# Attention units: the causal mask added by a matmul, the maximum taken by a plain reduction, the exponential read from PSUM, heads split one by one

## The diff under test

- The causal mask is no longer added by VectorE from a 512-wide strip. A third matmul of each unit, bf16, multiplies the identity by a 128 x 128 tile of 0 and -1e30 into the last 128 columns of the scores.
- VectorE takes the negated maximum by a plain reduction of the score bank and writes no copy. The exponential reads the score bank; TensorE may write that bank again after the exponential, not after the maximum.
- Each head is split into high and low part by itself (64 partitions, 32 times) instead of two heads together (128 partitions, 16 times). The half that is copied out of the accumulation bank now lies in `head_sum`.
- `pcs` has two buffers, and a wait for the mask before the first swap of rotary halves is gone.

```diff
@@ -86,7 +86,9 @@
         wl = sb("wl", [P, R, KB, P], F32R)
         work = sb("work", [P, 5 * SEQ])
         ident = sb("ident", [P, P])
-        seen = sb("seen", [P, SEQ], BF16)
+        identb = sb("identb", [P, P], BF16)
+        causal = sb("causal", [P, P])
+        causalb = sb("causalb", [P, P], BF16)
         cmask = sb("cmask", [P, QT, 2, CS])
         vec_nat = sb("vec_nat", [4, P])
         pe_nat = sb("pe_nat", [LP, P])
...
@@ -328,9 +330,6 @@
                 src = tmpf if k == 0 else qf[n // 4 % 2][:, k - 2, :]
                 q = HD // 2
                 sp.wait_ge(s_pf, n + 1)
-                if not rn:
-
-                    sp.wait_ge(s_cst, 3)
                 if rn:
 
                     sp.wait_ge(s_r2, rn)
...
@@ -674,9 +673,11 @@
             def unit_exp(u, i):
 
                 act.wait_ge(s_nm, u + 1)
+                if u >= 3:
+                    act.wait_ge(s_pt, u - 2)
                 n, b = (i + 1) * P, u % 4
-                nc.scalar.activation(prob[:, u % 3, 0:n], prob[:, u % 3, 0:n], ACT.Exp,
-                                     bias=negmax[:, b:b + 1], scale=-1.0, accum_out=psumrow[:, b:b + 1]).then_inc(s_ex, 1)
+                nc.scalar.activation(prob[:, u % 3, 0:n], ps[:, BS + u % 2, 0:n], ACT.Exp,
+                                     bias=negmax[:, b:b + 1], accum_out=psumrow[:, b:b + 1]).then_inc(s_ex, 1)
 
             def unit_hi(u, i):
                 act.wait_ge(s_pt, u + 1)
...
@@ -688,16 +689,12 @@
             def head_copy(n, pairs, bank):
 
                 act.wait_ge(s_pv, pairs)
-                if n:
-
-                    act.wait_ge(s_os, n)
-                x = extra if n < HEADS else swapped[0:HD, :]
-                nc.scalar.activation(x[:, :], ps[HD:P, bank, :], ACT.Copy).then_inc(s_ob, 1)
-
-            def heads_hi(n, o):
-
-                act.wait_ge(s_os, 2 * n + 2)
-                nc.scalar.activation(o[:, n % KB, :], head_sum, ACT.Copy).then_inc(s_oh, 1)
+                nc.scalar.activation(head_sum[0:HD, :], ps[HD:P, bank, :], ACT.Copy).then_inc(s_ob, 1)
+
+            def head_hi(n, o):
+
+                act.wait_ge(s_os, n + 1)
+                nc.scalar.activation(o[n % 2 * HD:(n % 2 + 1) * HD, n % HEADS // 2, :], head_sum[HD:P, :], ACT.Copy).then_inc(s_oh, 1)
 
             def cmp_exp(H):
                 act.wait_ge(s_cdf, H + 1)
...
@@ -739,21 +736,18 @@
                     if u % 16 == 1:
 
                         act.wait_ge(s_ct, u // 16 + 1)
-                        if u >= 16:
-
-                            act.wait_ge(s_pv, 8 * (u // 16) - 1)
-                        nc.scalar.activation(pcs[0:2 * CS, :], ps[0:2 * CS, BX, :], ACT.Copy).then_inc(s_cc, 1)
+                        nc.scalar.activation(pcs[0:2 * CS, u // 16 % 2, :], ps[0:2 * CS, BX, :], ACT.Copy).then_inc(s_cc, 1)
                     if w == 2 and u > 8:
                         head_copy(u // 8 - 1, 4 * (u // 8), BO + (u // 8 - 1) % 2)
-                    if u % 16 == 4 and u > 8:
-                        heads_hi(u // 16 - 1, oh)
+                    if w == 4 and u > 8:
+                        head_hi(u // 8 - 1, oh)
                     if turned and w == (5 if item[1] == 1 else 3):
                         item_hi(*item)
                     if u // 8 < NSA_ITEMS - 2 and w == 4:
                         c = 4 + 4 * (g + 1) + v // 8
                         hi(c + 2, (c + 2) % R)
             head_copy(HEADS - 1, 4 * HEADS, BO + 1)
-            heads_hi(KB - 1, oh)
+            head_hi(HEADS - 1, oh)
 
             def load_table(func):
 
...
@@ -888,10 +882,12 @@
                     if v == 0 and not first:
                         fox_value_hi(par, GROUPS + pair + 1, U // 2 - 4)
                     n = HEADS + 2 * pair
+                    if v == 0 and not first:
+                        head_hi(n - 2, oh2)
                     if v == 2 and not first:
                         head_copy(n - 1, U // 2, BO + 1)
                     if v == 4 and not first:
-                        heads_hi(KB + pair - 1, oh2)
+                        head_hi(n - 1, oh2)
                     if v == 6:
                         head_copy(n, U // 2 + 2, BO)
                     if more and v in (1, 3, 5):
...
@@ -914,8 +910,9 @@
             for pair in range(1, 7):
                 fox_stages(pair)
             fox_stages(7, more=False)
+            head_hi(2 * HEADS - 2, oh2)
             head_copy(2 * HEADS - 1, (NSA_UNITS + FOX_UNITS) // 2, BO + 1)
-            heads_hi(2 * KB - 1, oh2)
+            head_hi(2 * HEADS - 1, oh2)
 
             out_act(C_WO1)
             ln_act(2, C_UP1, (0, 2, 4, 6), ACT.Gelu_apprx_tanh)
...
@@ -1040,6 +1037,9 @@
             item_steps(2)
             conv_turn(1)
 
+            def mask(bank, i, stop=True):
+                return nc.tensor.matmul(ps[:, bank, i * P:(i + 1) * P], identb[:, :], causalb[:, :], start=False, stop=stop)
+
             def nsa_scores(u):
                 g, v = u // 32, u % 32
                 h, i, br = v // 8, v % 4, v % 8 // 4
...
@@ -1050,11 +1050,11 @@
                     if h == 0:
                         pe.wait_ge(s_sw[par], 32 * (g // 2 + 1))
                 if u >= 2:
-                    pe.wait_ge(s_nm, u - 1)
+                    pe.wait_ge(s_ex, u - 1)
                 n, b = (i + 1) * P, BS + u % 2
                 for part in range(2):
-                    last = nc.tensor.matmul(ps[:, b, 0:n], qs[par][:, h, i * P:n], (ks, kw)[br][par][:, part, 0:n], start=part == 0, stop=part == 1)
-                last.then_inc(s_sc, 1)
+                    nc.tensor.matmul(ps[:, b, 0:n], qs[par][:, h, i * P:n], (ks, kw)[br][par][:, part, 0:n], start=part == 0, stop=False)
+                mask(b, i).then_inc(s_sc, 1)
 
             def bank_free(H):
 
...
@@ -1114,7 +1114,7 @@
                 if p % 4 == 1:
                     pe.wait_ge(s_cl, H // 2 + 1)
                     for part in range(2):
-                        nc.tensor.matmul(ps[0:HD, bank, :], vcs[:, part, H % 2, g, :], pcs[:, :], start=False, stop=False)
+                        nc.tensor.matmul(ps[0:HD, bank, :], vcs[:, part, H % 2, g, :], pcs[:, H // 2 % 2, :], start=False, stop=False)
 
             def down_half(c, k, m, h, src_h, src_l, at, start, stop):
                 hi_w, lo_w = (w[:, c % R, :, :].rearrange("p k c -> p (k c)")[:, h * 512:(h + 1) * 512] for w in (wh, wl))
...
@@ -1125,9 +1125,10 @@
 
                 if not h:
                     pe.wait_ge(s_wl, c0 + k + 1)
-                pe.wait_ge(s_ol, heads // 2 + k + 1)
+                pe.wait_ge(s_ol, heads + 2 * k + 2)
                 down_half(c0 + k, k, 0, h, oh, ol, OUT_AT, k == 0, False)
 
+            pe.wait_ge(s_cst, 4)
             pe.wait_ge(s_cmpr, 1)
             cmp_scores(0)
             item_steps(3)
...
@@ -1240,10 +1241,10 @@
 
                 def bank_ready(m):
                     if m == QT - 1:
-                        pe.wait_ge(s_ol, heads // 2)
+                        pe.wait_ge(s_ol, heads)
 
                 def block_ready(k):
-                    pe.wait_ge(s_ol, heads // 2 - KB + k + 1)
+                    pe.wait_ge(s_ol, heads - HEADS + 2 * k + 2)
 
                 down_pe(c0, KB, n, oh, ol, OUT_AT, range(1, QT), bank_ready, block_ready, (0, 2), range(1, QT))
 
...
@@ -1303,10 +1304,11 @@
                     pe.wait_ge(s_bl[par], rows_landed)
                 if v == 4:
                     pe.wait_ge(s_plb, pair + 1)
-                pe.wait_ge(s_nm, u - 1)
+                pe.wait_ge(s_ex, u - 1)
                 n, b = (i + 1) * P, BS + v % 2
                 nc.tensor.matmul(ps[:, b, 0:n], fqs[par][:, h, i * P:n], fkd[par][:, h, 0, 0:n], start=True, stop=False)
-                nc.tensor.matmul(ps[:, b, 0:n], fqb[par][:, h, i * P:n], fkd[par][:, h, 1, 0:n], start=False, stop=True).then_inc(s_sc, 1)
+                nc.tensor.matmul(ps[:, b, 0:n], fqb[par][:, h, i * P:n], fkd[par][:, h, 1, 0:n], start=False, stop=False)
+                mask(b, i).then_inc(s_sc, 1)
 
             def fox_pv(p):
                 pair, h, q = (p - NSA_UNITS // 2) // 4, p % 4 // 2, p % 2
...
@@ -1414,7 +1417,7 @@
             nc.vector.reciprocal(gate[:, :, :], gate[:, :, :]).then_inc(s_ge, 1)
             for n in range(2):
                 dve.wait_ge(s_ld[1 + n], 16)
-            nc.vector.tensor_copy(seen[:, :], swapped).then_inc(s_cst, 1)
+            nc.vector.tensor_copy(causalb[:, :], causal[:, :]).then_inc(s_cst, 1)
             cmp_blocks(1)
 
             def conv_copy(l):
...
@@ -1444,12 +1447,7 @@
 
             def unit_max(u, i):
                 dve.wait_ge(s_sc, u + 1)
-                if u >= 3:
-
-                    dve.wait_ge(s_pt, u - 2)
-                n = (i + 1) * P
-                nc.vector.tensor_tensor_reduce(out=prob[:, u % 3, 0:n], in0=ps[:, BS + u % 2, 0:n], in1=seen[:, SEQ - n:SEQ], scale=-1.0, scalar=3e38,
```

(39 more changed lines are left out.)

## The program it belongs to

```python
s_s = jnp.einsum('bgrqd,bgqkd->bgrqk', qr, k_sel).astype(jnp.float32) * scale
p_s = masked_softmax(s_s, (pos <= t[:, None])[:, :, None])
s_w = jnp.einsum('bgrqd,bgkd->bgrqk', qr, k_band).astype(jnp.float32) * scale
p_w = masked_softmax(s_w, win_mask)
return gc[..., 0:1] * o_c + gc[..., 1:2] * o_s + gc[..., 2:3] * o_w
...
logits = jnp.einsum('bhqd,bhkd->bhqk', q[:, :, s0:s1], k[:, :, :s1]).astype(jnp.float32) * scale
logits = logits + cum[:, :, s0:s1, None] - cum[:, :, None, :s1]
p = masked_softmax(logits, causal)
outs.append(jnp.einsum('bhqk,bhkd->bhqd', p.astype(v.dtype), v[:, :, :s1]))
...
x = layer_norm(ALPHA * x + y, ln1_g[i], ln1_b[i])
f = conv_ffn(x, ffn_w_up[i], ffn_conv_w[i], ffn_conv_b[i], ffn_w_down[i])
x = layer_norm(ALPHA * x + f, ln2_g[i], ln2_b[i])
```

## Where the time went without the edit

| | |
|---|---|
| time, median of 3 (lowest, highest) | 1398.04 us (1397.12, 1401.29) |
| the profiled execution: its time, its span | 1398.04 us, 1396.3 us |
| mean granted clock of TensorE | 0.991 |
| TensorE busy (PE) | 1334.5 us, 96% |
| TensorE weight loads (PEld) | 1109.4 us, 79% |
| VectorE (DVE) | 676.2 us, 48% |
| ScalarE (ACT) | 661.7 us, 47% |
| GpSimd (POOL) | 614.9 us, 44% |

### Its profile

How to read it: one execution, slowest core, us unless ns; L and a number is a source line. 1 busy time by engine, 2 the same in 40 slices (tenths; PEclk the granted TensorE clock), 3 DMA queues, 4 the chain that set the end, 5 groups by cost and what they waited for, 6 DMA issues and landing times.

```text
span 1396.3 us, 19827 instructions
## 1 busy us (share of the span) xinstructions
PE 1334.5 (96%) x6858; PEld 1109.4 (79%) x6858; DVE 676.2 (48%) x1487; ACT 661.7 (47%) x1233; POOL 614.9 (44%) x406
## 2 busy tenths in 40 slices
PE   8979999979999999999999999998999999999997
PEld 6868787867888888888888778887788888888886
DVE  3347777775644443440018666768374444341006
ACT  4347777765244444442113766767234444443120
POOL 2257767763434444444434222222235444444441
PEclk9999999999999999999999999999999999999999
DMA  9432221112323333334233321212423333334321
GB/s 292 106 76 54 48 74 48 53 50 96 90 86 111 90 92 103 94 102 136 91 91 93 83 63 47 77 62 76 151 66 116 104 92 90 105 92 134 97 70 61
DMA packets 170239, 127.79 MB, mean 92 GB/s; under 512 B 24033, under 2 KB 155733, under 8 KB 170165
## 3 DMA queue, kind: packets, MB, share of 16 engines
q1 hardware_dynamic: 170164, 126.83, 31.1%
HBM read 117.17 MB, written 4.39 MB: 87 GB/s over the span
## 4 chain that ended last, share of the span: by engine, by line
PE 76%; DVE 11%; issue 4%; POOL 3%; ACT 3%; DMA 1%; SPq 1%; POOLq 0%; DVEq 0%; ACTq 0%
PE ps L930 15%; PE ps L932 14%; PE ps L931 14%; PE ps L1184 7%; PE ps L1186 7%; PE ps L1183 7%; PE ps L1089 2%; DVE xt L1609 2%; PE ps L1103 2%; POOL qs L508 1%; DVE ptl L1469 1%; PE ps L1056 1%; DVE prob L1451 1%; DVE xt L1599 1%; DVE stats L1603 1%
## 5 line engine op out<-in xcount | busy, mean ns | idle before, releaser
L467 POOL TENSOR_TENSOR wl<-raw,wh 128x1024 fp32r<-128x1024 f32 x178 | 432.0, 2429 | 660.6 <-ACT wh L586 660.5
L930 PE MATMUL ps<-xh,wh 128*128 128x512 f32 x968 | 381.9, 395 | 0.7 <-ACT qf L660 0.7
L932 PE MATMUL ps<-xh,wl 128*128 128x512 f32 x968 | 378.4, 391 | 0.0
L931 PE MATMUL ps<-xl,wh 128*128 128x512 f32 x968 | 377.7, 390 | 0.0
L586 ACT ACTIVATE wh<-raw 128x1024 fp32r<-128x1024 f32 x192 | 201.7, 1051 | 200.3 <-PE ps L1186 190.8
L932 PEld LDWEIGHTS ps<-xh,wl 128*128 128x128 f32 x968 | 181.8, 188 | 38.6
L930 PEld LDWEIGHTS ps<-xh,wh 128*128 128x128 f32 x968 | 182.1, 188 | 36.3 <-ACT qf L660 1.9
L931 PEld LDWEIGHTS ps<-xl,wh 128*128 128x128 f32 x968 | 182.3, 188 | 34.1
L1630 DVE SCALAR_TENSOR_TENSOR work<-ps,conv,work 128x511 f32<-128x511 f32 x88 | 66.0, 750 | 221.4 <-ACT work L813 156.2
L1184 PE MATMUL ps<-wl,gh 128*128 128x512 f32 x352 | 139.6, 396 | 0.0
L678 ACT ACTIVATE prob<-prob,negmax 128x128 f32<-128x128 f32 x192 | 107.4, 559 | 67.0 <-DVE negmax L1451 65.0
(11 more groups left out here) (198 smaller groups left out, 1993.4 us busy)
## 6 DMA issues: line engine op xcount, KB each, us to landing
raw<-in_ffn_w_up SPq DMA_DIRECT2D x88, 512.0 KB, 3.8
raw<-in_ffn_w_down SPq DMA_DIRECT2D x44, 512.0 KB, 3.5
raw<-in_fox_w_in SPq DMA_DIRECT2D x24, 512.0 KB, 4.1
raw<-in_nsa_w_in SPq DMA_DIRECT2D x12, 512.0 KB, 5.0
xt<-in_x SPq DMA_DIRECT2D x8, 512.0 KB, 5.1
raw<-in_nsa_w_in SPq DMA_DIRECT2D x16, 256.0 KB, 3.9
raw<-in_nsa_w_o SPq DMA_DIRECT2D x8, 512.0 KB, 3.9
raw<-in_fox_w_o SPq DMA_DIRECT2D x8, 512.0 KB, 3.5
```

The lines of the kernel that those rows point to most:

```text
L467: nc.gpsimd.tensor_tensor(wl[:, slot, :, :], raw[:, slot, :, :], wh[:, slot, :, :].bitcast(F32), ALU.subtract).then_inc(s_wl, 1)
L930: nc.tensor.matmul(o, ah, bh, start=start, stop=False)
L931: nc.tensor.matmul(o, ah, bl, start=False, stop=False)
L932: return nc.tensor.matmul(o, al, bh, start=False, stop=stop)
```

## Expected

TensorE was taken to set the pace in both attention stages, busy about 38 of 40 us. Mask matmuls adding 9 to 15 us, less some 4 us of VectorE relief, gave plus 5 to 11 us: 1405 us, range 1390 to 1417.

## On the chip

New time over old: 1.0117, so slower.

The changed kernel took 1415.39 us (median of 4; 1414.56 to 1416.51) against 1398.37 us before. The ratio of the two is 1.0117 with a 95% interval of 1.01 to 1.0135: 17 us slower, where 7 us were forecast. The profiled execution has a span of 1414.0 us at a mean granted clock of 0.99.

What follows compares the result with a forecast made beforehand.

Steps and rivals of the forecast that it cites:

- the direction: Whole kernel: slower, at 1405 us, with chances of 0.56 slower, 0.17 within 0.3% and 0.27 faster.
- VectorE as a sum of relief: VectorE: 16 us off for accumulator reads, 11 us back for head splits; some 4 us gained where TensorE waits.
- the maximum itself gets no shorter: VectorE's main pass in each unit: taken as no shorter; only the accumulator read, 0.081 us a unit, goes.
- The matmul term: TensorE, 192 units: 0.055 to 0.095 us each, 11 to 18 us; 9 to 15 us stay on the path.
- Score banks held until the exponential: Score banks: held longer, but released over 1 us before TensorE comes back to the bank.
- ScalarE's additional high parts: ScalarE: about 10 us more for the additional high parts of heads, off the path.
- The other side: VectorE queues cause TensorE's waits; relief removes a good half of 26 us, masks fill the rest: about 1386 us; faster 0.27.

## Afterwards

### Why the direction was right and the size was wrong

**The main cause.** Two things of similar weight made the kernel 17 us slower. The 192 added matmuls take TensorE's time in stages that TensorE bounds: with nothing but a zero matmul of the same size added to each unit, the old kernel went from 1398.4 to 1406.2 us, and with the whole unit's part of the change (mask matmul, plain maximum, exponential from the bank, heads still split two together) to 1407.9 us. And the split of the heads one by one holds VectorE and GpSimd up ahead of steps that TensorE waits for: as the only change it took the old kernel from 1397.3 to 1409.4 us (the executions spread over 5 us; in the profiled one, 1405.8 us, the two stages were 7.8 us longer), and the changed kernel without its masks was still at 1406.5 us. Taken singly, the medians make 7.8 to 9.5 us for the matmuls and 7.5 to 12 us for the splits.

**The step that failed: VectorE as a sum of relief.** The prediction took 16 us off VectorE for the accumulator read that goes away, gave 11 us back for 16 more splits of 0.7 us each, and booked some 4 us gained on the path, as 34 waits times 0.1 us. Both terms were wrong, and so was the sign: in place of 4 us gained there were 7.5 to 12 us lost. The sum didn't follow from its own terms either: 34 times the 0.081 us of one read is 2.8 us, and with the splits taken off (5 us left in 192 units, 0.03 us each) it is 1 us.

- The accumulator read had cost next to nothing. In the old kernel it overlaps what comes next, as VectorE's timeline shows:

```profile
970.56 0.56 DVE L1451 CUSTOM_DVE_ANT_0 prob<-ps,seen 128x384 f32<-128x384 f32 x1
971.04 0.08 DVE L1451 DVE_READ_ACCUMULATOR2_ANT negmax<- 128x1 f32 x1
971.04 0.16 DVE L1458 RECIPROCAL rinv<-psumrow 128x1 f32<-128x1 f32 x1
```

  Read and inverse start together, at 971.04 us, 0.48 us after the maximum. Where an instruction stands directly behind the maximum, it starts 0.48 us (384 keys) and 0.61 us (512 keys) after it in the old kernel and 0.47 and 0.59 to 0.60 us in the changed one, in the median: 0.01 us less, not 0.08. That the maximum itself gets no shorter was assumed rightly: 0.482 us a unit against 0.483 us. VectorE's step of the unit gained almost nothing from the change.
- The splits cost 30 us, not 11 us: 41.7 us for 32 of them against 11.6 us for 16. Undisturbed one takes 0.68 us, over 64 partitions as over 128, so twice as many are 22 us. The rest comes where they now run beside GpSimd's low parts, and then VectorE's instruction ends some 0.55 us after GpSimd's: six took 2.76 us, each behind a low part of weights of 2.39 us, and six 1.65 to 1.67 us, each behind a low part of keys or queries of 1.52 to 1.55 us. The Trainium skill has this rule in "SBUF — State Buffer", section "Who interferes with whom": a VectorE instruction with two SBUF inputs contends with a GpSimd instruction that reads SBUF. The trace agrees: the split reads two SBUF operands and took up to 2.76 us, while the units' low parts, which read one operand from PSUM, stayed at 0.68 us for 512 elements.
- What counts is not that sum but the place. In the second stage the six long splits of 2.76 us cost nothing as long as TensorE has projection products to run: against the kernel with the unit's part alone, the start of a unit's scores drifted by less than 0.2 us in 59 units. All of the loss there, 4.4 us, came where no projection is left. Half of it lies in the last pair of heads: a split stretched GpSimd's low part of the weights from 2.40 to 2.75 us, the steps behind it came late, and VectorE's scaling of 128 keys met GpSimd's next low part and took 1.90 us in place of 0.29. Of the rest, 1.4 us are the final wait for a unit's low part that stood behind a split, 2.08 us in place of 0.71 in the kernel with the unit's part alone; the last 0.9 us come behind that wait and stay open.
- In the first stage the loss comes in steps of 0.3 to 0.6 us, each shortly after a split among the compressed branch's steps. The split stretches GpSimd's next scaling (0.98 us in place of 0.66), for which TensorE waits, and makes VectorE's next maxima late.
- With only the place of these splits changed, the changed kernel went from 1415.4 to 1409.1 us, TensorE's waits for GpSimd's probabilities in the first stage from 8.7 to 6.1 us, and the wait of 2.08 us became 0.71 us. That run changed two things at once, the order on VectorE and the meeting with GpSimd (the splits took 35.1 us in place of 41.7), and does not tell the share of each.

**The matmul term: about right, from two errors that cancel.** The prediction put 0.055 to 0.095 us on a mask matmul, the upper end from transposes of 128 columns and the lower without a row, and let about a sixth of them hide in waits, which left 9 to 15 us on the path. The trace prices it at 0.07 us behind scores of 128 keys and 0.13 us behind longer ones, 0.11 us in the mean and 22 us in all; the runs show 8 to 10 us on the path. That the sum came out near was luck: the matmul was dearer than thought and hid better. In the run with a zero matmul about 9 us fell into waits that had been there, and about 5 us of the 22 stay open.

Its price isn't that of its columns. With a zero matmul of 16 columns in place of 128 the kernel took 1407.6 against 1406.2 us, and the time from a unit's scores (384 keys) to the second product behind them stayed at 0.79 us. The traces point to weight loads. The mask's takes 0.096 us and the next product's 0.19 us, and it looks as if a matmul this short can't cover the one behind it: the second product starts 0.32 us after the first, not 0.23. That reading is argued from the order of starts; no run changed a weight load alone. The Trainium skill says in "TensorE: Matmul & The Clock Gate", section "Back-to-back issue gap", that load and matmul together set the spacing, about 81 ns at 128 columns. By that figure the estimate would be 192 times 0.081, 15.6 us; this kernel's mean of 0.11 us is higher, and the measurement decides. The fp32r loads of 0.19 us around the mask may be the reason; no run shows it.

**Score banks held until the exponential: borne out.** It was put off the path, and the unit's part alone, which has it together with the plain maximum and the exponential from the bank, was within 1.7 us of the kernel with only a zero matmul added. TensorE's waits for ScalarE ahead of scores were 2.2 us in the whole trace after the change (1.9 and 0.3 us), and those for VectorE's maximum had been 1.7 us before.

**ScalarE's additional high parts: right for the sum, missed once.** The high parts of the heads went from 9.9 to 20.1 us, the 10 us that were forecast, and ScalarE got 9 us busier in all (671.1 for 661.7) without bounding a stage. At the very end of the second stage one high part did stand in the chain: the last split waited 1.34 us for it, with the last unit's low part behind.

**The other side.** The rival was that the relief on VectorE would remove a good half of TensorE's 26 us of waits. It did not happen, since there was no relief. The same waits did shrink, to 19 us, but by being filled.

### What to carry to other kernels

Before an instruction is booked as a saving, look whether the next one on its engine starts while it runs: one that overlaps gives nothing back when it goes. For work added to an engine that isn't the bottleneck, ask at which step of the schedule it lands, what stands behind it in that engine's order, and whether another engine then holds what it needs; its sum says little, and 2.76 us can be free in one place while 0.68 us costs TensorE a wait in another. And look at what it delays on the other engine too: here a split that waited for GpSimd then held GpSimd up in its turn. On a TensorE that runs without gaps, price a small matmul by how much later the work behind it starts, not by its columns.

### What the runs showed of the hardware

- A bf16 matmul of 16 columns between fp32r matmuls costs TensorE as much as one of 128: from the scores of 384 keys to the second product behind them it was 0.79 us with either, and 0.66 us without.
- VectorE's read of its accumulator (0.08 us) ran beside the next instruction, so a plain reduction in place of one with an accumulated output and a mask from SBUF took as long (0.482 us against 0.483 us), and the instruction behind it started only 0.01 us earlier.
- A VectorE subtraction with both inputs in SBUF was stretched from 0.68 to 2.76 us by a GpSimd subtraction that had started 0.17 us before it. Where VectorE's started first, by 0.18 us, it kept its 0.68 us and GpSimd's went from 2.39 to 2.75 us.
- A VectorE scaling of 128 x 128 with one tile from SBUF was stretched as well, from 0.29 to 1.90 us, when it started 0.56 us after such a GpSimd subtraction.
- The VectorE subtraction took 0.68 us over 64 partitions as over 128 (512 elements each), so splitting it by partitions doubled its cost.
